# Last conditioning weights in a home of their own, and narrow products placed among wide ones

### Which function is being tuned?

```python
mod_x = split(silu(c) @ w_ada + b_ada, 6)        # six conditioning rows: ada0 .. ada5
p = modulate(rmsnorm(x), mod_x[0], mod_x[1]) @ w_in
y_gla = rmsnorm(gla_bidir(q, k, v, ...)) * silu(g)   # gated linear attention, 4 heads, chunks of 64
y_hy  = x2 * fftconv(x1 * fftconv(v))                # two long convolutions, as DFT matrix products
x = x + mod_x[2] * (concat(y_gla, y_hy) @ w_out)
h = modulate(rmsnorm(x), mod_x[3], mod_x[4])
# expert choice: 16 experts, each takes 32 tokens
hid = silu(xs @ w_gate[e]) * (xs @ w_up[e])
x = x + mod_x[5] * scatter(hid @ w_down[e] * vals)
```

### What does the change do?

The four last weight tiles of ada5 go to `late`, which is a part of `work` (columns 0 to 4095), instead of into ring places that the output product uses first, and they are loaded ahead of the experts' first load instead of behind its third. The homes of the experts' loads change their order, so that the home that shares its place with `late` comes later, and the ring's homes wait for other tiles. On TensorE `ada(3)` goes behind the second `from_spectrum` (its result in banks 4 and 5 instead of 0 and 1), and `mod(2, 3)` between the two halves of `out_gla`; ScalarE's `mod(2)` follows.

```diff
-        ADA_BANK, MOD_BANK, GATE_BANK = [6, 6, 4, 0, 0, 2], [5, 5, 0, 0], (4, 2)
+        ADA_BANK, MOD_BANK, GATE_BANK = [6, 6, 4, 4, 0, 2], [5, 5, 0, 0], (4, 2)
...
-        slot_1 = [t % SLOTS if t < T_IN else TURNS[EG + (t - T_IN) % SLOTS_1] if t < T_OUT else TURNS[(t - T_OUT) % SLOTS] for t in range(T_MOE)]
+        slot_1 = [t % SLOTS if t < T_IN else TURNS[EG + (t - T_IN) % SLOTS_1] if t < T_OUT else TURNS[min(t - T_OUT, (t - T_OUT) % EG + 2 * EG)] for t in range(T_MOE)]
...
+        late = cut(0, EG, 1024)
+
+        def weight(t):
+            return late[:, t - (T_MOE - EG), :] if t >= T_MOE - EG else ring[:, slot_1[t], :]
...
-        homes = [*more[0:3], *(in_ring(TURNS_2[EG * i]) for i in (2, 0, 1)), *more[3:]]
-        HOMES, RING_HOMES = len(homes), (4, 5, 3)
+        homes = [*more[0:2], *(in_ring(TURNS_2[EG * i]) for i in (1, 2, 0)), *more[2:]]
+        HOMES, RING_HOMES = len(homes), (4, 2, 3)
...
             def load_weight(t):
                 src, n = stream[t]
-                if t >= SLOTS:
+                if t >= T_MOE - EG:
+                    sp.wait_ge(ring_full[slot_1[t]], 16 * fills_1[t] - 16)
+                elif t >= SLOTS:
                     sp.wait_ge(tiles_done, before_1[t])
-                sp.dma_start(ring[:, slot_1[t], 0:n], src).then_inc(ring_full[slot_1[t]], 16)
+                sp.dma_start(weight(t)[:, 0:n], src).then_inc(ring_full[slot_1[t]], 16)
...
                 if q == 0:
                     sp.wait_ge(conv_out, 2)
                     sp.wait_ge(y_ready, 1)
-                elif q == RING_HOMES[2]:
                     for t in range(T_MOE - EG, T_MOE):
                         load_weight(t)
+                elif q == RING_HOMES[1]:
+                    sp.wait_ge(tiles_done, T_OUT + EG)
+                elif q == RING_HOMES[2]:
                     sp.wait_ge(tiles_done, T_OUT + KD)
                 elif q == RING_HOMES[0]:
-                    sp.wait_ge(tiles_done, T_OUT + KD + EG)
-                elif q == RING_HOMES[1]:
                     sp.wait_ge(tiles_done, T_MOE)
...
             row(3)
-            mod(2)
             split_out(0)
             squares_o(0)
+            mod(2)
...
             to_spectrum(3).then_inc(u_ready, 1)
-            ada(3, 0, 8)
             pe.wait_ge(state_ready, 14)
             scores_gla(0)
             scores_gla(1)
-            mod(2, 3)
-            pe.wait_ge(mod_taken, 3)
             from_spectrum(1, 0)
             from_spectrum(1, 1)
+            ada(3, 0, 8)
             pe.wait_ge(scT_ready, 2)
             pe.wait_ge(sblk_ready, 8)
             pe.wait_ge(sblk_act, 8)
             out_gla(0)
+            pe.wait_ge(conv_out, 2)
+            mod(2, 3)
             out_gla(1)
-            pe.wait_ge(conv_out, 2)
+            pe.wait_ge(mod_taken, 3)
             ada(4, 0, 8)
```

More of the change, by code:

```diff
@@ L1847, in tile @@
                 pe.wait_ge(ring_full[slot_1[t]], 16 * fills_1[t])
-                return ring[:, slot_1[t], :]
+                return weight(t)
             def turn(src, ready, bank=0):
```

### What does the profiler show before the change?

The page is one execution under the profiler, slowest core; times in us unless marked ns, Lnnn a source line. Parts: engine busy times, 40 slices in busy tenths (PEclk is TensorE's granted clock), DMA queues, the critical chain, the costliest instruction groups (busy, mean ns, idle before and its releaser), DMA issues.

```text
span 1542.4 us, 22551 instructions
## 1 busy us (share of the span) xinstructions
PE 1298.7 (84%) x9326; PEld 964.6 (63%) x9326; DVE 637.5 (41%) x941; ACT 498.1 (32%) x756; POOL 107.3 (7%) x117
## 2 busy tenths in 40 slices
PE   5999999785555555656599999999999999999997
PEld 2388667431101101211286999999999987999997
DVE  2624746310100100100377665566545548566554
ACT  2425414310000000000237543445343438544443
POOL 0010110100000000000028000000000008000000
PEclk8999999798887877777799999999999999999999
DMA  9532736979999999999841466555566751355662
GB/s 368 194 98 80 249 134 268 417 309 420 417 421 419 418 421 419 420 420 419 325 155 56 128 199 188 167 178 173 185 196 184 212 156 57 97 177 163 192 201 70
DMA packets 137965, 376.69 MB, mean 244 GB/s; under 512 B 9422, under 2 KB 56959, under 8 KB 137702
## 3 DMA queue, kind: packets, MB, share of 16 engines
q1 hardware_dynamic: 137894, 375.68, 67.1%
HBM read 373.55 MB, written 1.05 MB: 243 GB/s over the span
## 4 chain that ended last, share of the span: by engine, by line
PE 64%; DMA 26%; DVE 3%; ACT 3%; SPq 1%; POOL 1%; issue 1%; ACTq 0%; DVEq 0%
PE psum L1930 16%; PE psum L1932 15%; PE psum L1931 15%; DMA ring<-in_w_up 6%; DMA work<-in_w_gate 6%; PE psum L2260 3%; DMA ring<-in_w_down 3%; DMA work<-in_w_down 3%; DMA tokens<-in_w_down 3%; PE psum L1866 2%; DMA ring<-in_w_ada 2%; DMA early<-in_w_gate 1%; DMA ring<-in_w_gate 1%; PE psum L2109 1%; SPq L572 1%; POOL work L756 1%
## 5 line engine op out<-in xcount | busy, mean ns | idle before, releaser
L1930 PE MATMUL psum<-parts 128*128 128x256 f32 (+1 forms) x1672 | 496.5, 297 | 12.1 <-DVE parts L1578 9.9
L1931 PE MATMUL psum<-parts 128*128 128x256 f32 (+1 forms) x1672 | 494.2, 296 | 0.0
L1932 PE MATMUL psum<-parts 128*128 128x256 f32 (+1 forms) x1672 | 494.0, 295 | 0.0
L1572 DVE TENSOR_TENSOR parts<-ring,parts 128x1024 fp32r<-128x1024 f32 x232 | 280.8, 1227 | 169.6 <-ACT parts L1040 168.9
L1930 PEld LDWEIGHTS psum<-parts 128*128 128x128 f32 x1672 | 321.5, 192 | 22.9 <-issue 14.3
L1932 PEld LDWEIGHTS psum<-parts 128*128 128x128 f32 x1672 | 321.6, 192 | 7.3
L1931 PEld LDWEIGHTS psum<-parts 128*128 128x128 f32 x1672 | 321.6, 192 | 7.2
L1040 ACT CAST parts<-ring 128x1024 fp32r<-128x1024 f32 x232 | 239.6, 1045 | 249.2 <-PE psum L1932 208.0
L2260 PE MATMUL psum<-ring,work 128*32 128x512 f32 x512 | 82.4, 778 | 71.7 <-DMA ring<-in_w_up 36.1
L1030 ACT ACTIVATE work<-psum 128x1024 f32<-128x1024 f32 x4 | 4.1, 1024 | 381.8 <-PE psum L2260 381.8
L2260 PE MATMUL psum<-work 128*32 128x512 f32 x512 | 84.8, 805 | 42.9 <-DMA work<-in_w_gate 24.5
(11 more groups left out here) (353 smaller groups left out, 1407.4 us busy)
## 6 DMA issues: line engine op xcount, KB each, us to landing
ring<-in_w_qkv_b SPq DMA_DIRECT2D x72, 512.0 KB, 4.3
work<-in_w_gate SPq DMA_DIRECT2D x16, 2048.0 KB, 22.9
ring<-in_w_up SPq DMA_DIRECT2D x16, 2048.0 KB, 23.4
ring<-in_w_ada SPq DMA_DIRECT2D x48, 512.0 KB, 8.5
work<-in_w_down SPq DMA_DIRECT2D x12, 2048.0 KB, 23.1
ring<-in_w_gate SPq DMA_DIRECT2D x44, 512.0 KB, 4.3
ring<-in_w_up SPq DMA_DIRECT2D x44, 512.0 KB, 5.2
ring<-in_w_down SPq DMA_DIRECT2D x44, 512.0 KB, 4.3
```

Source lines behind the costliest of these rows:

```text
L1572: dve.tensor_tensor(part_of(lo_slots, t, n), ring[:, slot_2(t), 0:n], part_of(hi_slots, t, n), ALU.subtract).then_inc(lo_ready, 1)
L1930: pe.matmul(out, lhsT[0], rhs[0], start=start, stop=False, skip_group_check=True)
L1931: pe.matmul(out, lhsT[0], rhs[1], start=False, stop=False, skip_group_check=True)
L1932: return pe.matmul(out, lhsT[1], rhs[0], start=False, stop=stop, skip_group_check=True)
```

### How long did it take before?

| | us |
|---|---|
| median of 3 runs | 1532.47 |
| lowest, highest | 1532.1, 1546.83 |
| the profiled execution's own time | 1544.27 |
| its span in the profile | 1542.4 |
| TensorE busy in the span | 1298.7 (84%) |
| DMA on the chain that ended last | 26% |

### Did it help?

Run time stayed within half a per cent, down by 0.37%.

| | before | after |
|---|---|---|
| median of 20 runs, us | 1536.78 | 1532.24 |
| lowest, highest, us | 1532.1, 1546.83 | 1528.03, 1538.64 |
| the profiled execution's own time, us | 1544.27 | 1535.85 |
| its span, us | 1542.4 | 1533.8 |

The ratio is 0.9963, with a 95% interval of 0.9947 to 0.9978: 5.7 us are saved (0.0037 of 1536.78). The first three runs of before had a median of 1532.47; all 20 lie in two groups with nothing between, eleven from 1532.1 to 1536.85 and nine from 1541.24 to 1546.83, and the traced execution is of the upper group. The median lies 0.24 us above the forecast's range of 1518 to 1532.

A forecast was written before the change was run, and what follows sets the result against it. From about 320 to 750 us the DMA of the experts' weights (418 to 420 GB/s) was taken as the bound, with TensorE always busy before. Savings of 2.7 and 5.4 us, together 8.1, off 1532.47 gave 1524.5 us, range 1518 to 1532.

The forecast's parts named there:

- Without the wait for the last conditioning weights the transposes behind it start 5.4 us sooner: At the last conditioning product: loading its weights ahead of the expert loads removes a 4.59 us wait; transposes start 5.4 us sooner.
- The inverse transform runs at a lowered clock because of narrow products ahead of it, and moving them saves 2.7 us: Second inverse transform: with only 2.6 us of narrow products ahead instead of about 5, 7.3 us instead of 9.96, saving 2.7.
- The start from 1532.47 us: Whole kernel: the old kernel's time, a median of three runs, from which the forecast took its saving of 8.1 us.
- The expert stream, which is the bound behind this stage, lets the saving through because it pauses: Experts' weight loads: the 9 us pause before about 319.7 us only shrinks, so time saved ahead moves the whole stream.
- A warmer clock in the transposes and router products, a microsecond more: Transposes and router products ahead of the experts: a higher clock may give a microsecond more.
- The rival, weights of the fifth conditioning row coming too late: Output product: late tiles delay it and dry the expert stream, losing over 8 us, to 1536 us; no separate chance given.

### Why the prediction missed, and by what

The main cause of the gain is that the last conditioning weights no longer wait behind expert loads. In the old kernel their four tiles were issued behind three loads of 2 MB on the same queue; TensorE waited 4.6 to 5.1 us for them and then worked at half its clock (granted clock 0.50; 3.6 us for 16 products that take 1.9 us at 1.00). With the new home and the place ahead of those loads alone, the products in their old order, the kernel was 0.38% faster (ratio 0.9962, 0.994 to 0.9983). Counted from the end of the last product of `to_spectrum`, the common point of all traces, its experts started at 92.2 us, 6.0 us sooner than in the execution of the old kernel whose transform ran at full clock (98.2 us). With the tiles in the new home but behind the third expert load, all else of the change in place, the wait was back (4.84 us), the experts started at 96.9 us, 4.7 us later again, and the ratio was 0.9992 (0.9966 to 1.0018).

The prediction said 1524.5 us with 1518 to 1532; 20 runs have a median of 1532.24 us. Point by point:

- **Without the wait for the last conditioning weights the transposes behind it start 5.4 us sooner.** Right. From the fifth conditioning product to the transposes the old kernel took 39.5 us in its first trace and 39.9 us in its second, the changed one 34.1 us: 5.4 and 5.9 us.
- **The inverse transform runs at a lowered clock because of narrow products ahead of it, and moving them saves 2.7 us.** This step failed. Its 9.96 us were taken for the price of the scores and modulation products placed ahead of it. The same kernel traced again took 7.17 us, and so did the new home with the products in their old order, in both cases at a granted clock of 1.00 from 215 to 230 us where the first trace had 0.77. At full clock the new order saves 0.2 us up to the fifth conditioning product (24.6 against 24.8), not 2.7. The saving was there to be had in some executions only. The times suggest that the order does act in them: alone it gave 0.9976 (0.9958 to 0.9994), and of 22 runs with the new order alone, or with the modulation product's part of it alone, only one was over 1541 us, where the old kernel, between them on the same chip, had 15 of 31. With the new home and the old order the times still fall into two groups, seven from 1529.93 to 1534.05 us and five from 1537.3 to 1541.37 us. But with the new order and the tiles behind the third load 2 of 10 runs were over 1541 us. That the order keeps the clock up in the transform fits this, and is not shown: the only trace with the lowered clock there is the first of the old kernel, and the two others with the old order have it no more than those with the new.
- **The start from 1532.47 us.** This failed too, and it is the larger part. The saving was read in an execution of 1544 us and taken from the median of three runs, two of which lay at the very low end; 20 runs put the median at 1536.78. Of the 7.7 us between forecast and result, 4.3 are this, and 3.4 that the medians differ by 4.5 us and not by 8.0. An execution that has no stretch of lowered clock to win back can't be given the saving of one that has.
- **The expert stream, which is the bound behind this stage, lets the saving through because it pauses.** Right, with little to spare. The ten loads ahead of the experts left a pause of 9 us in the first trace and of 7 us in the second; in the changed kernel it is a dip of 2 us. Counted as the time by which windows of 1 us fall short of 420 GB/s, from 80 to 120 us after the common point, the stream lost 10.1 and 8.3 us in the two traces of the old kernel and 2.6 and 2.2 us in the two of the changed one. At full clock 6.0 us at the experts' start gave 5.4 us at the start of the last expert product (529.4 against 534.8 us) and 5.6 us at the second block. A further microsecond ahead of the experts would find hardly any pause left; a kernel that tries it was not run.
- **A warmer clock in the transposes and router products, a microsecond more.** Not borne out as an effect of the change: the router products took 5.66 us in the first trace of the old kernel and 3.71 in the second, 3.71 and 4.09 us in the two of the changed kernel. The difference is again between executions.
- **The rival, weights of the fifth conditioning row coming too late.** It did not happen: issued 10 us later (225.1 instead of 215.3 us), they were there when TensorE began at 238.1 us, without a wait.

What stays open is when the clock falls. The last expert product ran at a granted clock of 0.50 to 0.57 in both traces of the old kernel, both of the changed one and the one with the new home alone (3.3 to 3.7 us), and at 1.00 in the other three (1.97 us). That is why with the order alone the second block began 1.8 us sooner than in the second trace of the old kernel, though the stream's last load had landed only 0.1 us sooner. Whether the change has a part in it, no run here shows.

### What carries over to other kernels?

On one queue, small loads that a product waits for go ahead of the large prefetches. That may take a home of its own; the home with the old place in the queue brought nothing that could be told from none here (ratio 0.9992). Before a saving is read from a row at a lowered clock, look for the same row in another execution: if the kernel's times fall into two groups, the row may hold in one of them only, and must not be taken from a time of the other. What is saved ahead of a stream that is the bound comes out of the stream's pause: here 6 us were saved, and the transfer time lost in the pause fell from 8.3 us to 2.6. That nothing more comes through once the pause is gone is argued and was not run. And where two traces are compared, count from an event that both share, and look at the clock of the last product before the end point, which here moved it by 1.7 us.

### What was not expected of the hardware?

The same kernel on the same input runs the same 32 products in 9.96 us or in 7.17 us, by a stretch at a granted clock of 0.77 that one execution had and another had not; with a second such stretch 90 us earlier (0.89 instead of 1.00 over 30 us) the first traced execution of the old kernel was 3.4 us behind the second at the end of the last `to_spectrum` product and lost 4.5 us more from there to the second block's first load; their spans are 6.8 us apart. Of the old kernel's 64 timed runs 31 took over 1541 us and 32 up to 1538.06 us, with one at 1540.39 us between them.
